# Feed-forward blocks of 512 columns instead of 1024 in the MLP of a hybrid decoder step

## The chip, the cores and the metric

The kernel runs on all eight cores of one Trainium2 chip. Each core works on its own data, with no exchange between cores: one of the eight prompt sequences (2048 tokens of 1024 values) and 16 of the 128 sample tokens. Every core holds all the weights it needs for that. The metric is the device time in microseconds (us) of the slowest core. The profile is that of one execution, on its slowest core, core 0.

## The reference, cut to what matters

One layer of a decoder. The first half (a pooling mixer and an RWKV-7 mixer behind a common input projection) is not touched. The second half is the MLP:

```python
D_MODEL = 1024; D_FF = 4 * D_MODEL
h2 = _rmsnorm(x, norm2_g)
x = x + (jnp.square(jax.nn.relu(h2 @ w_up)) @ w_down).astype(x.dtype)
...
y_prompt = _rmsnorm(hp, norm_f_g)      # the last norm, over the layer's output
y_sample = _rmsnorm(hs, norm_f_g)
```

w_up is 1024 x 4096 and w_down 4096 x 1024, both float32 in device memory. What is computed is h2 @ w_up, its relu, the square, the product with w_down, the sum with x, and the last norm.

## The kernel before

All instructions go through a recording class, Prog. Prog.op (line 112 emits) and Prog.dma (line 146) append to one list per engine, in the order in which the Python code runs, and put in the semaphore waits that the named tiles call for. Nothing is reordered: each engine works down its list, and an instruction that waits holds up everything behind it on its engine. All DMAs of the MLP are issued by SyncE (SP), in order too. A wait is kept per named tile: WUP and WDN are one name for each of their two buffers, actT has a name for each slice.

A first part (to about 1482 us of the profiled execution) does the mixers and leaves X1, the residual stream, in on-chip memory: 16 tiles of 128 tokens, and X1s with the 16 sample tokens. Then comes a barrier, and the MLP.

**Tiles.** FB is the block width: 1024 of the 4096 feed-forward columns, so nfb = 4 blocks. WUP (two buffers of 8 x FB per partition, bf16) holds a block's columns of w_up, WDN (two buffers) its rows of w_down. Each block comes in as 16 chunks of 128 x 1024 float32: 8 of w_up and 8 of w_down. A chunk is loaded into one of two staging buffers stgm, and cast to bf16 from there: w_up by VectorE, which multiplies by norm2's gain on the way (tensor_scalar into WUP), w_down by ScalarE (activation Copy into WDN). block_chunks returns for each chunk the pair (load, cast). The load of chunk k + 2 is recorded behind the cast of chunk k, whose staging buffer it takes.

**The prelude.** A loop over 17 token tiles (tcol): ScalarE copies the tile to xb16 (bf16, one buffer), TensorE transposes it in 8 pieces, VectorE copies the result into H2T (for the sample tile H2Ts). Behind each tile stand the cast of one chunk of block 0 and the load of the chunk two further on. In the profile these are xb<-X, ps<-CB,xb, H2T<-ps, and WUP<-stgm or WDN<-stgm.

**The blocks.** For each block fb, the loop over groups: four groups of 4 token tiles (512 tokens), and a fifth with the 16 sample tokens. A group has two phases on TensorE:

- up: for each slice fc of 128 columns, 8 matmuls into a bank of PSUM (ps<-H2T,WUP); ScalarE's relu into rl (one buffer); VectorE's square into actT[fc].
- down: for each token tile and each half dh of the output columns, one matmul per slice fc (ps<-WDN,actT), then VectorE's add into X1 with the row's norm factor (X<-ps,rs,X). The add reads the bank and X1, and writes X1.

So a prompt group is 64 + 64 matmuls of 512 columns, 8 relus and squares and 8 adds. There are 8 banks of PSUM, given out in turn.

**The next block's chunks.** At the head of groups 0 to 3 of a block stand four chunks of the next one: chunks 0 to 7 (casts on VectorE) at groups 0 and 1, chunks 8 to 15 (casts on ScalarE) at groups 2 and 3. The loads of chunks 0 and 1 stand at the head of the block.

**The last norm.** In the last block each token tile's two adds are followed by ScalarE's sum of squares (Square into xb16, and the accumulator read), Ln and Exp on statB, by VectorE's multiplication with the norm factor and the gain (X<-X,statB,GF), here called the normalisation, and by the store to y.

Of the kernel before, what the change touches and what calls it, by code (L numbers as in the profile page):

```python
# [6 lines left out]
F32, BF16 = mybir.dt.float32, mybir.dt.bfloat16  # L7
AF = mybir.ActivationFunctionType
ALU = mybir.AluOpType
# [3 lines left out]
D = 1024  # L13
# [271 lines left out]
def build_program():  # L285
# [19 lines left out]
    with es:  # L305
        P = Prog(nc, es)
        M = Mem(nc)
# [41 lines left out]
        G2 = lambda c: pcol[:, 46 + c:47 + c]  # L349

        try:
# [4 lines left out]
            stg = [M.alloc(f"stg{i}", [128, IN_W], F32) for i in range(2)]  # L356
            half = NCST // 2 + 1
            for i, (a, b) in enumerate([(0, min(IN_W, NCST)), (min(IN_W, NCST), NCST)]):
                if b <= a:
# [3 lines left out]
                     reads=[("stg", i)], writes=["CB"])  # L363
# [8 lines left out]
                 reads=["pcol"], writes=["pder"])  # L372
            P.op("dve", lambda e: e.tensor_scalar(out=pder[:, 14:18], in0=pcol[:, 26:30], scalar1=-1.0, scalar2=1.0, op0=ALU.mult, op1=ALU.add),
                 reads=["pcol"], writes=["pder"])
# [11 lines left out]
            stg = [M.alloc(f"stgw{i}", [128, IN_W], F32) for i in range(2)]  # L386
            for c in range(8):
# [3 lines left out]
                     lambda e, c=c, s=s: e.tensor_scalar(out=WIN[:, c, :], in0=stg[s][:, :], scalar1=G1(c), scalar2=None, op0=ALU.mult),  # L391
# [612 lines left out]
                raise _Stop()  # L1004
            P.barrier()
            M.release(mA)
            FB = 1024
            GF = M.alloc("GF", [128, D], F32)
            P.dma(GF[:], rows_d[2, :].partition_broadcast(128), writes=["GF"], sem="par")
            WUP = [M.alloc(f"WUP{i}", [128, 8, FB], BF16) for i in range(2)]  # L1010
            WDN = [M.alloc(f"WDN{i}", [128, 8, D], BF16) for i in range(2)]
            stg = [M.alloc(f"stgm{i}", [128, FB], F32) for i in range(2)]
            xb16 = M.alloc("xb16", [128, D], BF16)
            H2T = M.alloc("H2T", [128, 8, T], BF16)
            H2Ts = M.alloc("H2Ts", [128, 8, NS], BF16)
            rl = M.alloc("rl", [128, 512], BF16)
            actT = M.alloc("actT", [128, 8, 512], BF16)
            statB = M.alloc("statB", [128, 8], F32)
            P.op("pool", lambda e: e.memset(statB[:, 7:8], RMS_EPS), writes=[("statB", 7)])
            nfb = DFF // FB  # L1020
# [18 lines left out]
            def block_chunks(fb):  # L1039
                sl = fb % 2  # L1040
                out = []
                for k in range(16):
                    s_ = k % 2
                    if k < 8:
                        c = k
                        d = lambda s_=s_, c=c: P.dma(stg[s_][:, :], w_up_d[c * 128:(c + 1) * 128, fb * FB:(fb + 1) * FB], writes=[("stgm", s_)], sem=f"wm{s_}")
                        f = lambda s_=s_, c=c: P.op("dve", lambda e: e.tensor_scalar(out=WUP[sl][:, c, :], in0=stg[s_][:, :], scalar1=G2(c), scalar2=None, op0=ALU.mult),
                                                   reads=[("stgm", s_), "pcol"], writes=[("WUP", sl)])
                    else:
                        fc = k - 8  # L1050
                        r0 = fb * FB + fc * 128
                        d = lambda s_=s_, r0=r0: P.dma(stg[s_][:, :], w_dn_d[r0:r0 + 128, :], writes=[("stgm", s_)], sem=f"wm{s_}")
                        f = lambda s_=s_, fc=fc: P.op("act", lambda e: e.activation(out=WDN[sl][:, fc, :], in_=stg[s_][:, :], func=AF.Copy),
                                                     reads=[("stgm", s_)], writes=[("WDN", sl)])
                    out.append((d, f))
                return out
# [6 lines left out]
            for tcol in range(NTILE + 1):  # L1063
                npart = 128 if tcol < NTILE else NS
                xa, xk = xap(tcol)
                P.op("act", lambda e: e.activation(out=xb16[0:npart, :], in_=xa, func=AF.Copy), reads=[xk], writes=["xb16"])
                pb, pk = bank()
                pbb = pb[:].bitcast(BF16)
                for c in range(8):
                    P.op("pe", lambda e: e.transpose(out=pbb[:, c * 128:c * 128 + npart], in_=xb16[0:npart, c * 128:(c + 1) * 128], identity=identb[0:npart, 0:npart]),  # L1070
                         reads=["xb16", "CB"], writes=[pk], inc=(c == 7))
                dst = H2T[:, :, tcol * 128:(tcol + 1) * 128] if tcol < NTILE else H2Ts[:, :, 0:NS]
                P.op("dve", lambda e: e.tensor_copy(out=dst, in_=pbb.rearrange("p (c t) -> p c t", c=8)[:, :, 0:npart]),
                     reads=[pk], writes=[("H2T", tcol)])
                if tcol < 16:
                    blk0[tcol][1]()
                    if tcol + 2 < 16:
                        blk0[tcol + 2][0]()
            for fb in range(nfb):
                sl = fb % 2  # L1080
                nxt = block_chunks(fb + 1) if fb + 1 < nfb else None
                if nxt is not None:
                    nxt[0][0]()
                    nxt[1][0]()
                gi = 0
                for (t0, nt, npart) in groups:
                    ncols = nt * npart
                    hsrc = (lambda c: H2T[:, c, t0 * 128:t0 * 128 + ncols]) if npart == 128 else (lambda c: H2Ts[:, c, 0:NS])
                    hkeys = [("H2T", t0 + k) for k in range(nt)]
                    if nxt is not None and gi < 4:  # L1090
                        for kk_ in range(4 * gi, 4 * gi + 4):
                            nxt[kk_][1]()
                            if kk_ + 2 < 16:
                                nxt[kk_ + 2][0]()
                    gi += 1
                    for fc in range(8):
                        pb, pk = bank()
                        for c in range(8):
                            P.op("pe", lambda e: e.matmul(pb[:, 0:ncols], lhsT=WUP[sl][:, c, fc * 128:(fc + 1) * 128], rhs=hsrc(c), start=(c == 0), stop=(c == 7)),
                                 reads=[("WUP", sl)] + hkeys, writes=[pk], inc=(c == 7))  # L1100
                        P.op("act", lambda e: e.activation(out=rl[:, 0:ncols], in_=pb[:, 0:ncols], func=AF.Relu), reads=[pk], writes=["rl"])
                        P.op("dve", lambda e: e.tensor_tensor(out=actT[:, fc, 0:ncols], in0=rl[:, 0:ncols], in1=rl[:, 0:ncols], op=ALU.mult), reads=["rl"], writes=[("actT", fc)])
                    for k in range(nt):
                        tcol = t0 + k
                        xa, xk = xap(tcol)
                        for dh in range(2):
                            pb, pk = bank()
                            for fc in range(8):
                                P.op("pe", lambda e: e.matmul(pb[0:npart, :], lhsT=actT[:, fc, k * npart:(k + 1) * npart], rhs=WDN[sl][:, fc, dh * 512:(dh + 1) * 512], start=(fc == 0), stop=(fc == 7)),
                                     reads=[("actT", fc), ("WDN", sl)], writes=[pk], inc=(fc == 7))  # L1110
                            P.op("dve", lambda e: e.scalar_tensor_tensor(out=xa[:, dh * 512:(dh + 1) * 512], in0=pb[0:npart, :], scalar=rs2[0:npart, tcol:tcol + 1],
                                                                         in1=xa[:, dh * 512:(dh + 1) * 512], op0=ALU.mult, op1=ALU.add),
                                 reads=[pk, xk, "rs2"], writes=[xk])
                        if fb == nfb - 1:
                            P.op("act", lambda e: e.activation(out=xb16[0:npart, :], in_=xa, func=AF.Square, accum_out=statB[0:npart, 0:1]), reads=[xk], writes=["xb16", ("statB", 0)])
                            P.op("act", lambda e: e.activation(out=statB[0:npart, 1:2], in_=statB[0:npart, 0:1], func=AF.Ln, scale=1.0 / D, bias=statB[0:npart, 7:8]),
                                 reads=[("statB", 0), ("statB", 7)], writes=[("statB", 1)])
                            P.op("act", lambda e: e.activation(out=statB[0:npart, 2:3], in_=statB[0:npart, 1:2], func=AF.Exp, scale=-0.5), reads=[("statB", 1)], writes=[("statB", 2)])
                            P.op("dve", lambda e: e.scalar_tensor_tensor(out=xa, in0=xa, scalar=statB[0:npart, 2:3], in1=GF[0:npart, :], op0=ALU.mult, op1=ALU.mult),
                                 reads=[xk, ("statB", 2), "GF"], writes=[xk])  # L1120
                            if npart == 128:
                                P.dma(y_d[tcol * 128:(tcol + 1) * 128, :], xa, reads=[xk], sem=f"yo{tcol % 4}")
                            else:
                                P.dma(ys_d[:, :], xa, reads=[xk], sem=f"yo{tcol % 4}")
# [64 lines left out]
```

How the kernel before makes its waits and increments, by code:

```python
    def _flush(self, eng, keep_last):  # L77
        p = self.pend[eng]
        last = p.pop() if (keep_last and p) else None
        for sem, val in p:
            self.streams[eng].append(lambda e, sem=sem, val=val: e.wait_ge(sem, val))
        self.pend[eng] = []
        return last
# [27 lines left out]
        def emit(e, name=name, a=a, k=k, w=w, sem=(self.csem[eng] if inc else None)):  # L111
            ins = getattr(e, name)(*a, **k)
            if w is not None:
                ins = ins._wait_ge(w[0], w[1])
            if sem is not None:
                ins.then_inc(sem, 1)
# [28 lines left out]
        def emit(e, out=out, in_=in_, s=s, kw=kw, w=w):  # L145
            ins = e.dma_start(out=out, in_=in_, **kw)
            if w is not None:
                ins = ins._wait_ge(w[0], w[1])
            ins.then_inc(s, 16)
```

## Time and profile before

| | |
|---|---|
| time, median of 3 runs | 2028.47 us (2027.84 to 2029.81) |
| the profiled execution's own time | 2030.23 us |
| its span, first to last instruction (core 0; all cores 2005.1 to 2028.7) | 2028.7 us |
| TensorE busy over the span | 1179.3 us, 58% |
| VectorE busy | 937.5 us, 46% |
| ScalarE busy | 685.4 us, 34% |
| bytes moved by DMA | 75.35 MB |

The busy shares are means over stages that have little in common. In the mixers TensorE waits often, and its granted clock changes between half and full. In the MLP, from about 1491 us, the prelude has the DMA engines at work, and the blocks have TensorE busy nearly all the time. An engine's share over the whole span therefore says nothing of a change to the MLP. That takes the timelines of its three stages, prelude, blocks, and last block with the final norm.

A row of a timeline has the start and the length of an instruction in us from the span's start, its engine, the line (L112 for all, as Prog.op emits them), the operation, output and inputs, the shapes, how many are merged in the row, and in brackets how long the engine had been idle before it and what ended that.

### The profile page before, as it was taken

What the parts mean: (1) busy time and instruction counts of PE and PEld (TensorE: products, weight loads), DVE (VectorE), ACT (ScalarE), POOL (GpSimd) and SP (SyncE); (2) the same over time, 40 slices, a digit from 0 to 9 for tenths busy, and PEclk for the clock granted to TensorE, in tenths of its full rate; (3) what the DMA queues carried; (4) which work ended last, traced back from release to release, by engine and by line L of the source; (5) the groups of instructions that cost most, each with busy time, mean ns of one, the idle gap of its engine ahead of it and who ended that gap; (6) DMA issues with size and microseconds to landing.
All of it is one profiled execution on the core that took longest, in us unless ns stands there. A gap on an engine that the chain in (4) does not pass through costs nothing.

```text
span 2028.7 us, 21913 instructions; the slowest of 8 cores (2005.1 to 2028.7 us)
## 1 busy us (share of the span) xinstructions
PE 1179.3 (58%) x8406; PEld 700.6 (35%) x8406; DVE 937.5 (46%) x1713; ACT 685.4 (34%) x1427; POOL 123.0 (6%) x132
## 2 busy tenths in 40 slices
PE   0111154464464564464465465465437999999997
PEld 0010033333343333333333333334323444444443
DVE  2213636546536536536536536636633334343354
ACT  0121043443443443443443343344323312222243
POOL 0000111011011001001001001001000000000000
PEclk9955576686786687687687687676667999999998
DMA  6631100000000000000000000000044312121011
GB/s 203 192 129 41 53 0 1 1 1 1 1 1 1 1 0 1 1 1 1 1 0 1 1 1 1 1 1 1 1 116 125 105 62 84 42 84 63 22 73 74
DMA packets 23122, 75.35 MB, mean 37 GB/s; under 512 B 4236, under 2 KB 5274, under 8 KB 21850
## 3 DMA queue, kind: packets, MB, share of 16 engines
q1 hardware_dynamic: 23018, 73.96, 11.5%
q8 instruction: 66, 1.08, 0.2%
q14 instruction: 38, 0.31, 0.1%
HBM read 62.85 MB, written 11.56 MB: 37 GB/s over the span
## 4 chain that ended last, share of the span: by engine, by line
PE 42%; DVE 23%; ACT 21%; DMA 9%; issue 4%; SPq 0%; DVEq 0%; ACTq 0%
PE ps L112 42%; ACT L L112 5%; ACT RN L112 3%; DVE Yw L112 3%; ACT hnb L112 2%; ACT UA L112 2%; DMA stgm<-w_up 2%; DVE ART L112 2%; DMA stgw<-w_in 1%; ACT E L112 1%; DVE gst L112 1%; ACT L112 1%; ACT rl L112 1%; DVE L L112 1%; DVE KA L112 1%
## 5 line engine op out<-in xcount | busy, mean ns | idle before, releaser
L112 PE MATMUL ps<-WDN,actT 128*128 128x512 bf16 (+1 forms) x1088 | 244.2, 382 | 6.0 <-DVE actT L112 5.1
L112 PE MATMUL ps<-H2T,WUP 128*128 128x512 bf16 x1024 | 226.1, 382 | 0.0
L112 ACT ACTIVATE L<-ps 128x512 bf16<-128x512 f32 x192 | 113.4, 599 | 203.7 <-PE ps L112 203.7
L112 ACT ACTIVATE rl<-ps 128x512 bf16<-128x512 f32 (+1 forms) x160 | 82.2, 514 | 274.9 <-PE ps L112 213.0
L112 PE MATMUL ps<-hT,WIN 128*128 128x257 bf16 (+1 forms) x1040 | 154.3, 318 | 2.2 <-ACT SG L112 2.2
L112 PEld LDWEIGHTS ps<-WDN,actT 128*128 128x128 bf16 (+1 forms) x1088 | 104.8, 97 | 140.8 <-DVE actT L112 19.7
L112 DVE TENSOR_TENSOR Q<-ps,Q 128x512 bf16<-128x512 f32 x192 | 131.0, 689 | 28.3 <-PE ps L112 25.4
L112 PEld LDWEIGHTS ps<-H2T,WUP 128*128 128x128 bf16 x1024 | 100.5, 98 | 123.1 <-issue 4.6
L112 PE MATMUL ps<-CB,Yo 128*128 128x128 bf16 (+1 forms) x68 | 10.0, 300 | 224.5 <-DVE Yo L112 224.5
L112 DVE SCALAR_TENSOR_TENSOR X<-ps,rs,X 128x512 f32<-128x512 f32 x128 | 96.0, 750 | 95.8 <-PE ps L112 95.4
L112 PEld LDWEIGHTS ps<-hT,WIN 128*128 128x128 bf16 x1040 | 114.6, 121 | 43.5 <-ACT SG L112 4.5
L112 PE MATMUL ps<-Q,L 128*128 128x128 bf16 x768 | 84.6, 241 | 67.3 <-ACT L L112 65.6
L112 PE MATMUL ps<-KK,honesf 128*128 128x256 f32 (+1 forms) x72 | 37.3, 615 | 148.1 <-ACT KK L112 148.1
L112 PE MATMUL ps<-UA,L 128*128 128x128 bf16 x640 | 104.4, 255 | 28.4 <-DVE L L112 28.4
L112 DVE TENSOR_TENSOR actT<-rl 128x512 bf16<-128x512 bf16 (+1 forms) x160 | 59.7, 373 | 124.2 <-ACT rl L112 124.2
L112 PE MATMUL ps<-L,UA 128*128 128x128 bf16 x768 | 114.4, 249 | 0.0
L112 PE MATMUL ps<-CB,hnb 128*128 128x128 bf16 (+1 forms) x136 | 16.9, 303 | 145.9 <-ACT hnb L112 145.9
L112 PEld LDWEIGHTS ps<-UA,L 128*128 128x128 bf16 x640 | 74.7, 117 | 34.2 <-DVE L L112 34.2
L112 PEld LDWEIGHTS ps<-Q,L 128*128 128x128 bf16 x768 | 51.5, 104 | 98.8 <-DVE UA L112 45.8
L112 PEld LDWEIGHTS ps<-CB,Yo 128*128 128x128 bf16 (+1 forms) x68 | 5.7, 129 | 231.2 <-DVE Yo L112 231.2
L112 PEld LDWEIGHTS ps<-L,UA 128*128 128x128 bf16 x768 | 82.9, 114 | 0.0
L112 DVE CAST UA<-ps 128x512 bf16<-128x512 f32 x80 | 55.3, 692 | 57.6 <-PE ps L112 57.6
(203 smaller groups left out, 2055.0 us busy)
## 6 DMA issues: line engine op xcount, KB each, us to landing
stgm<-w_up SPq DMA_DIRECT2D x32, 512.0 KB, 4.7
stgm<-w_down SPq DMA_DIRECT2D x32, 512.0 KB, 4.2
stgw<-w_in SPq DMA_DIRECT2D x8, 1152.0 KB, 6.8
X<-x SPq DMA_DIRECT2D x16, 512.0 KB, 13.9
y<-X SPq DMA_DIRECT2D x16, 512.0 KB, 2.6
stgw<-w_out SPq DMA_DIRECT2D x8, 512.0 KB, 4.2
S0q<-swkv SPq DMA_DIRECT2D x8, 256.0 KB, 2.9
wkv_s<-S1q SPq DMA_DIRECT2D x8, 256.0 KB, 2.0
```

Of the source, the lines that this page charges most:

```text
L112: ins = getattr(e, name)(*a, **k)
```

## The change

The block width goes from 1024 to 512 columns, and what follows from it is written with two new numbers: NFC = FB // 128 = 4 slices in a block, and NCH = 8 + NFC = 12 chunks. There are now 8 blocks. A chunk of w_up has 128 x 512 values (256 KB instead of 512 KB, rows of 2 KB), a chunk of w_down keeps 128 x 1024. The groups take three chunks each at their head instead of four. Each down product sums 4 slices instead of 8, so X1 is read and written twice as often. The number and size of the matmuls stay.

```diff
-            FB = 1024
+            FB = 512
+            NFC = FB // 128
+            NCH = 8 + NFC
...
-            WDN = [M.alloc(f"WDN{i}", [128, 8, D], BF16) for i in range(2)]
-            stg = [M.alloc(f"stgm{i}", [128, FB], F32) for i in range(2)]
+            WDN = [M.alloc(f"WDN{i}", [128, NFC, D], BF16) for i in range(2)]
+            stg = [M.alloc(f"stgm{i}", [128, D], F32) for i in range(2)]
...
-            actT = M.alloc("actT", [128, 8, 512], BF16)
+            actT = M.alloc("actT", [128, NFC, 512], BF16)
...
-                if tcol < 16:
+                if tcol < NCH:
                     blk0[tcol][1]()
-                    if tcol + 2 < 16:
+                    if tcol + 2 < NCH:
                         blk0[tcol + 2][0]()
...
                     if nxt is not None and gi < 4:
-                        for kk_ in range(4 * gi, 4 * gi + 4):
+                        for kk_ in range(3 * gi, min(3 * gi + 3, NCH)):
                             nxt[kk_][1]()
-                            if kk_ + 2 < 16:
+                            if kk_ + 2 < NCH:
                                 nxt[kk_ + 2][0]()
                     gi += 1
-                    for fc in range(8):
+                    for fc in range(NFC):
...
-                            for fc in range(8):
+                            for fc in range(NFC):
...
```

In the order of the engines' lists this shows as follows. ScalarE before, from block 0's groups 0 and 1 (16 relus) to the sample group: rl is the relu's output, WDN the next block's buffer, x8 eight in a row.

```order
L112 ACTIVATE rl_133<-ps 128x512 x16
L112 ACTIVATE WDN_85_127<-stgm_86_128 128x1024
L112 ACTIVATE WDN_85_127<-stgm_87_129 128x1024
L112 ACTIVATE WDN_85_127<-stgm_86_128 128x1024
L112 ACTIVATE WDN_85_127<-stgm_87_129 128x1024
L112 ACTIVATE rl_133<-ps 128x512 x8
```

The same place now, groups 0 to 3 and the sample group.

```order
L112 ACTIVATE rl_133<-ps 128x512 x8
L112 ACTIVATE WDN_85_127<-stgm_86_128 128x1024
L112 ACTIVATE rl_133<-ps 128x512 x4
L112 ACTIVATE WDN_85_127<-stgm_87_129 128x1024
L112 ACTIVATE WDN_85_127<-stgm_86_128 128x1024
L112 ACTIVATE WDN_85_127<-stgm_87_129 128x1024
L112 ACTIVATE rl_133<-ps 128x512 x4
L112 ACTIVATE rl_133<-ps 128x16 x4
```

Of the four w_down casts one now stands alone ahead of group 2's relus, and three ahead of group 3's, where before four stood ahead of each.

VectorE before, groups 0 and 1 of a block: the casts of w_up into WUP, the squares into actT, the adds into X.

```order
L112 TENSOR_SCALAR WUP_83_125<-stgm_86_128,pcol_49 128x1024
L112 TENSOR_SCALAR WUP_83_125<-stgm_87_129,pcol_49 128x1024
L112 TENSOR_SCALAR WUP_83_125<-stgm_86_128,pcol_49 128x1024
L112 TENSOR_SCALAR WUP_83_125<-stgm_87_129,pcol_49 128x1024
L112 TENSOR_TENSOR actT_134<-rl_133 128x512 x8
L112 SCALAR_TENSOR_TENSOR X_1_43<-ps,rs_9_51,X_1_43 128x512 x8
```

VectorE now, groups 0 to 2.

```order
L112 TENSOR_SCALAR WUP_83_125<-stgm_86_128,pcol_49 128x512
L112 TENSOR_SCALAR WUP_83_125<-stgm_87_129,pcol_49 128x512
L112 TENSOR_SCALAR WUP_83_125<-stgm_86_128,pcol_49 128x512
L112 TENSOR_TENSOR actT_134<-rl_133 128x512 x4
L112 SCALAR_TENSOR_TENSOR X_1_43<-ps,rs_9_51,X_1_43 128x512 x8
L112 TENSOR_SCALAR WUP_83_125<-stgm_87_129,pcol_49 128x512
L112 TENSOR_SCALAR WUP_83_125<-stgm_86_128,pcol_49 128x512
L112 TENSOR_SCALAR WUP_83_125<-stgm_87_129,pcol_49 128x512
L112 TENSOR_TENSOR actT_134<-rl_133 128x512 x4
L112 SCALAR_TENSOR_TENSOR X_1_43<-ps,rs_9_51,X_1_43 128x512 x8
L112 TENSOR_SCALAR WUP_83_125<-stgm_86_128,pcol_49 128x512
L112 TENSOR_SCALAR WUP_83_125<-stgm_87_129,pcol_49 128x512
```

The casts of a block's w_up are spread over three groups, three, three and two, ahead of four squares each; the eight adds of a group stay eight.

## Rows read from the trace of the kernel before

**Rows 1.** Timeline of ScalarE in the prelude, copies of tiles 0, 8 and sample:
```profile
1491.48 1.06 ACT L112 ACTIVATE xb<-X 128x1024 bf16<-128x1024 f32 x1 [9.50 <-DMA wkv_p<-Yw]
...
1508.93 1.06 ACT L112 ACTIVATE xb<-X 128x1024 bf16<-128x1024 f32 x1 [1.12 <-PE ps L112]
...
1540.42 1.04 ACT L112 ACTIVATE xb<-X1s 16x1024 bf16<-16x1024 f32 x1
```

**Rows 2.** Timeline of VectorE in the prelude, two casts that waited for loads:
```profile
1497.84 0.75 DVE L112 TENSOR_SCALAR WUP<-stgm,pcol 128x1024 bf16<-128x1024 f32 x1 [3.48 <-DMA stgm<-w_up]
...
1503.79 0.75 DVE L112 TENSOR_SCALAR WUP<-stgm,pcol 128x1024 bf16<-128x1024 f32 x1 [3.33 <-DMA stgm<-w_up]
```

**Rows 3.** Busy time in block 1: stretch, length, engines, clock, DMA share, GB/s:
```profile
1662.00:1780.00 118.00, 116.91 (x593) 52.78 (x592) 46.01 (x82) 28.81 (x48) 0.00 (x0) 1.00 0.23 72
```

**Rows 4.** Timeline of TensorE: first phase, one later, sample group, two block starts:
```profile
1541.89 16.47 PE L112 MATMUL ps<-H2T,WUP 128*128 128x512 bf16 x64
...
1600.79 13.98 PE L112 MATMUL ps<-H2T,WUP 128*128 128x512 bf16 x64
1614.60 13.98 PE L112 MATMUL ps<-WDN,actT 128*128 128x512 bf16 x64
...
1656.04 1.76 PE L112 MATMUL ps<-H2Ts,WUP 128*128 128x16 bf16 x64
...
1662.15 13.99 PE L112 MATMUL ps<-H2T,WUP 128*128 128x512 bf16 x64
...
1898.39 13.99 PE L112 MATMUL ps<-H2T,WUP 128*128 128x512 bf16 x64
```

**Rows 5.** Timeline of VectorE in the last block: add, normalisations, first and eighth square:
```profile
1943.57 0.75 DVE L112 SCALAR_TENSOR_TENSOR X<-ps,rs,X 128x512 f32<-128x512 f32 x1 [1.04 <-PE ps L112]
1946.10 1.28 DVE L112 SCALAR_TENSOR_TENSOR X<-X,statB,GF 128x1024 f32<-128x1024 f32 x1 [1.78 <-ACT statB L112]
...
1959.64 1.28 DVE L112 SCALAR_TENSOR_TENSOR X<-X,statB,GF 128x1024 f32<-128x1024 f32 x1 [1.78 <-ACT statB L112]
1960.84 0.41 DVE L112 TENSOR_TENSOR actT<-rl 128x512 bf16<-128x512 bf16 x1
...
1968.45 0.43 DVE L112 TENSOR_TENSOR actT<-rl 128x512 bf16<-128x512 bf16 x1 [0.66 <-ACT rl L112]
...
2014.89 1.28 DVE L112 SCALAR_TENSOR_TENSOR X<-X,statB,GF 128x1024 f32<-128x1024 f32 x1 [1.78 <-ACT statB L112]
```

**Rows 6.** Groups by shape, VectorE: count, busy us, mean ns, idle before:
```profile
L112 DVE CAST GLO<-stgw 128x512 bf16<-128x512 f32 x1 | 0.4, 427 | 1.1 <-DMA stgw<-g_lora_up 1.1
```

**Rows 7.** DMA issues of the page: count, KB each, median us to landing:
```profile
stgm<-w_up SPq DMA_DIRECT2D x32, 512.0 KB, 4.7
...
S0q<-swkv SPq DMA_DIRECT2D x8, 256.0 KB, 2.9
```

**Rows 8.** The tile S0q, into which the eight 256 KB loads of swkv go:
```profile
DMA to landing us min/median/max: 2.7/2.9/4.0
```

**Rows 9.** Timeline of ScalarE, group 2 of block 0: last relu, w_down casts:
```profile
1614.91 0.60 ACT L112 ACTIVATE rl<-ps 128x512 bf16<-128x512 f32 x1 [1.13 <-PE ps L112]
1615.41 2.14 ACT L112 ACTIVATE WDN<-stgm 128x1024 bf16<-128x1024 f32 x2
1620.76 1.06 ACT L112 ACTIVATE WDN<-stgm 128x1024 bf16<-128x1024 f32 x1 [3.22 <-DMA stgm<-w_down]
```

**Rows 10.** Timeline of VectorE: group 2's last square, a sample group's first and last:
```profile
1615.54 0.42 DVE L112 TENSOR_TENSOR actT<-rl 128x512 bf16<-128x512 bf16 x1 [1.30 <-ACT rl L112]
...
1656.98 0.16 DVE L112 TENSOR_TENSOR actT<-rl 128x16 bf16<-128x16 bf16 x1
...
1659.88 0.17 DVE L112 TENSOR_TENSOR actT<-rl 128x16 bf16<-128x16 bf16 x1 [0.25 <-ACT rl L112]
```

**Rows 11.** Busy time by microsecond near the end, columns as in rows 3:
```profile
2010.00:2011.00 1.00, 0.28 (x11) 0.18 (x8) 0.62 (x1) 0.32 (x2) 0.00 (x0) 1.00 0.00 0
...
2014.00:2015.00 1.00, 0.00 (x0) 0.00 (x0) 0.11 (x1) 0.87 (x5) 0.00 (x0) 0.79 0.00 0
```

More of the change, by code:

```diff
@@ L1041, in block_chunks @@
                 out = []
-                for k in range(16):
+                for k in range(NCH):
                     s_ = k % 2
@@ L1045, in block_chunks @@
                         c = k
-                        d = lambda s_=s_, c=c: P.dma(stg[s_][:, :], w_up_d[c * 128:(c + 1) * 128, fb * FB:(fb + 1) * FB], writes=[("stgm", s_)], sem=f"wm{s_}")
-                        f = lambda s_=s_, c=c: P.op("dve", lambda e: e.tensor_scalar(out=WUP[sl][:, c, :], in0=stg[s_][:, :], scalar1=G2(c), scalar2=None, op0=ALU.mult),
+                        d = lambda s_=s_, c=c: P.dma(stg[s_][:, 0:FB], w_up_d[c * 128:(c + 1) * 128, fb * FB:(fb + 1) * FB], writes=[("stgm", s_)], sem=f"wm{s_}")
+                        f = lambda s_=s_, c=c: P.op("dve", lambda e: e.tensor_scalar(out=WUP[sl][:, c, :], in0=stg[s_][:, 0:FB], scalar1=G2(c), scalar2=None, op0=ALU.mult),
                                                    reads=[("stgm", s_), "pcol"], writes=[("WUP", sl)])
@@ L1107, in build_program @@
                             pb, pk = bank()
-                            for fc in range(8):
-                                P.op("pe", lambda e: e.matmul(pb[0:npart, :], lhsT=actT[:, fc, k * npart:(k + 1) * npart], rhs=WDN[sl][:, fc, dh * 512:(dh + 1) * 512], start=(fc == 0), stop=(fc == 7)),
-                                     reads=[("actT", fc), ("WDN", sl)], writes=[pk], inc=(fc == 7))
+                            for fc in range(NFC):
+                                P.op("pe", lambda e: e.matmul(pb[0:npart, :], lhsT=actT[:, fc, k * npart:(k + 1) * npart], rhs=WDN[sl][:, fc, dh * 512:(dh + 1) * 512], start=(fc == 0), stop=(fc == NFC - 1)),
+                                     reads=[("actT", fc), ("WDN", sl)], writes=[pk], inc=(fc == NFC - 1))
                             P.op("dve", lambda e: e.scalar_tensor_tensor(out=xa[:, dh * 512:(dh + 1) * 512], in0=pb[0:npart, :], scalar=rs2[0:npart, tcol:tcol + 1],
```

## Prediction

> **What bounds the kernel now.** I read the stretches first, then TensorE's timeline, then the engines beside it. The change touches only what runs after 1491 us. There the kernel has three stages.
>
> The prelude (1491 to 1542 us) transposes the 17 token tiles while the 16 chunks of weight block 0 come in. Up to tile 8 ScalarE's copies follow each other every (1508.93 - 1491.48) / 8 = 2.18 us, but the last one starts at 1540.42, where that rhythm alone would have had it at 1491.48 + 16 x 2.18 = 1526.4 [rows 1]. The rest is waiting for chunks: VectorE's casts come in pairs, one pair every 1503.79 - 1497.84 = 5.95 us [rows 2]. So the prelude is bound by loading.
>
> Blocks 0 to 2 are bound by TensorE: in the 118 us of block 1 it is busy for 116.9 at a granted clock of 1.00, VectorE for 46.0 [rows 3]. A phase of 64 matmuls takes 1614.60 - 1600.79 = 13.81 us, 0.216 us each [rows 4]. Blocks 0 to 2 take 1898.39 - 1541.89 = 356.5 us, 2.5 of which are the half clock at the start (64 matmuls in 16.47 where the same take 13.99 later) [rows 4].
>
> The last block, 1898.39 to the span's end at 2028.7, takes 130.3 us and is nearly even between TensorE (2 x 13.81 a group) and VectorE: from one group's first square to the next, VectorE needs 8 squares, a wait, two adds and four normalisations.
>
> **Work that only changes its shape.** The matmuls keep their number and size, and their cadence sets an ideal 8 x 32 x 0.216 = 55.3 us of prompt work in a block of 512 columns. The adds into X double (8 in each group of half the matmuls). One takes 0.75 us [rows 5], and in the down phase one falls due every 4 x 0.216 = 0.86 us, so they stay hidden, with 0.11 to spare; without that cover each would cost its 0.75. The up casts become 64 of 512 columns. For one I take 0.43 us, from a cast of the same shape [rows 6].
>
> **The prelude shortens: -11.6 us.** Its chunks are 8 of 256 KB and 4 of 512 KB, not 16 of 512 KB. A 512 KB chunk of w_up lands 4.7 us after its issue, and the trace's 256 KB loads of the same row length in 2.9 (median; 2.7 to 4.0) [rows 7, 8]. A pair's cycle is then about 2.9 + 0.43 + 0.3 = 3.6. The first cast has 0.5 MB less ahead of it: 1496.2 (estimate, between 1495 and 1497.8). Chunk 6 is cast at 1507.0; chunk 8 is issued at 1507.4. A w_down chunk is cast 4.3 us after its staging buffer was free (1615.41 + 1.06 to 1620.76) [rows 9], so at 1511.7. Chunk 10, in the same buffer, follows at 1517.1, chunk 11 at 1519.1, the copy of tile 12 at 1520.1, and four more at 2.18 put the last copy at 1528.8 instead of 1540.42. The bounds are -14.0 (rhythm alone) and 0. The up phase of block 0 starts at 1541.89 - 11.6 = 1530.3.
>
> **Each group's change of phase now waits: about 0.75 us.** After an up phase the last relu starts 0.31 us after the next phase's first matmul (1614.91 against 1614.60), its square 0.63 later and lasts 0.43 [rows 4, 9, 10]: the last slice of actT is there 1.37 us after the change of phase. With 8 slices its matmul falls due at 7 x 0.216 = 1.51, so nothing waits. With 4 it falls due at 3 x 0.216 = 0.65: TensorE waits 0.72 and a few hundredths for the semaphore, 0.75.
>
> **The chunk loads of a group now stand before a phase half as long.** VectorE reaches the next group's casts 0.94 us after the change of phase (as with the first square at 1656.98 against 1656.04) [rows 4, 10]. In groups 0 and 1, two chunks are there and the third was issued only when the first was cast: 0.94 + 0.43 + 2.9 + 0.43 = 4.7 us to the first square. The four squares follow every (1968.45 - 1960.84) / 7 = 1.09 us [rows 5], so the fourth starts at 7.96 instead of 6.91 + 0.94 = 7.85: a wait of 0.86. With the slowest landing, 4.0, it is 1.96.
>
> Group 2 is worse. Its third chunk is the first of w_down, whose cast sits in ScalarE's queue ahead of that group's four relus, and it is issued only when chunk 6 was cast: 0.94 + 0.43 + 4.3 + 0.97 (the next instruction after a cast) + 0.63 + 3 x 1.09 + 0.43 = 10.96, where the fourth slice falls due at 6.91 + 0.65 = 7.56: TensorE waits 3.4. In group 3 the three casts run in the down phase before it, as the kernel before has them throughout; 0.75 remains. Together 0.86 + 0.86 + 3.4 + 0.75 = 5.87 a block.
>
> **The sample groups.** Their chain goes by VectorE's squares, every (1659.88 - 1656.98) / 7 = 0.41 us [rows 10]; eight of them and two short down phases take 1662.15 - 1656.04 = 6.11 [rows 4]. With four: 0.94 + 3 x 0.41 + 0.22 to the last slice, 5 matmuls, 0.1 more as the same sum needs for the 6.11: 3.6. One block: 55.3 + 5.87 + 3.6 = 64.7 (all but the last); seven: 452.9, and 2.5 for the half clock at the start.
>
> **The last block becomes VectorE's.** A token tile's two adds, its norm on ScalarE and the normalisation behind it come every (1959.64 - 1946.10) / 3 = 4.51 us whatever TensorE does [rows 5]: 2.53 from the second add to the normalisation, 1.20 from there to what follows it. Four tiles are 18 us, where a group's two phases are now 13.8. Group 0: adds at 8.7 and 9.6, normalisations at 12.1 and three times 4.51 later, next group's squares at 26.9. Then per group: 3.69 for four squares, 0.4 to 0.7 for the matmul, 0.86 to 1.73 to the second add (clock 1.00 or half), 2.53, 13.53, 1.20: 22.2 to 23.4, and I take 22.8. The last normalisation starts at 26.9 + 2 x 22.8 + 21.6 = 94.1. Behind it come 2028.7 - 2014.89 = 13.8 us now [rows 5], less four squares (1.66) and four matmuls (0.86): 11.3. The block takes 105.4 us, for half of the work that took 130.3.
>
> **The clock.** From 2010.3 to 2014.8 us TensorE did almost nothing, and the granted clock went from 1.00 to 0.50 within slice 2014 [rows 11]. The sample groups, with a matmul of 0.22 every 0.41, left it at 1.00 [rows 3]. Group 2's wait lasts 4.0 us with three matmuls of 0.22 in it, between the two. One fall costs what block 0 pays at its start, 16.47 - 13.99 = 2.5 us [rows 4]. I count five falls in seven blocks: 12.4, with 0 and 17.4 as ends.
>
> **The sum.** 1530.3 + 2.5 + 452.9 + 105.4 = 2091.1, and 12.4 for the clock: 2103.5 against this execution's span of 2028.7, so +74.8. Its own time was 2030.23, 1.5 more than its span, and the median of the runs 2028.47; on the median the sum gives 2103.
>
> **Rivals.** (1) *The clock holds* in group 2: 2103 - 12.4 = 2091. For it: the wait is shorter than the one that let the clock fall. Against: it is closer to that than to the sample groups.
>
> (2) *Half the bytes don't land sooner.* If a 256 KB chunk takes 4.0 us, the slowest of its kind [rows 8], 14 groups wait 1.1 more (15.4) and the prelude's three pairs lose 3.3: 2122. For it: the eight cores load at the same time. Against: the median of 2.9. The Trainium skill (DMA: Bandwidth & Descriptors, section "Anatomy of one DMA — SWDGE (gpsimd) path") says that a transfer pays about 2.0 us whatever its size, plus its bytes at 436 GB/s, measured on a path that this kernel doesn't use; by it, as an estimate, halving a chunk saves 0.6 us, a chunk would land after 4.1, and the sum would be some 2123. By that rule this rival is the forecast; the rows (4.7 against 2.9) save three times as much.
>
> (3) *The last block stays with TensorE*, if adds and norms of different tiles overlap: a block like the others and a short tail, 1530.3 + 2.5 + 8 x 64.7 + 5 + 12.4 = 2068. Against: VectorE's queue is in order and sat 1.8 us before each normalisation.
>
> (4) *Faster: TensorE never waits.* Place: the change of phase. If the last slice were always there in time, eight blocks would take 8 x (55.3 + 2.6) + 2.5 = 465.7 behind a start at 1530.3, with some 14 of tail: 2010. It decides from waits of under 18 us in all; 28 waits of 0.75 alone are 21, and the last block speaks against it too.
>
> (5) *No change*: gains and losses cancel; no sum here comes near.
>
> **How the numbers follow.** Forecast 0.51, (1) 0.27, (2) 0.13, (3) 0.04, (4) 0.03, (5) 0.02. The range takes in the forecast, (1) and (2) with a few us for the prelude's and the group waits' bounds: 2085 to 2124; outside lie (3), (4), (5) and the ends of the others. A measurement tells some 0.2% from no change: faster 0.03, within 0.02, slower 0.95.
>
> **What would show it.** The last copy of the prelude near 1529; TensorE idle before the down phases by 0.7 to 0.9 us and in every third group of a block by 3 to 4 us, released by actT; blocks of 65 to 67 us; in the last block groups of 22 to 23 us with VectorE's normalisations 4.5 us apart and TensorE idle for some 8 us in each. The prediction is wrong if ScalarE's first w_down cast doesn't hold the relus, if the chunks of groups 0 and 1 land after more than 3 us, or if the last block's groups take 16 us or less.

## The result, and the profile after

The kernel with blocks of 512 columns takes 2100.64 us (median) against 2028.75 before, a ratio of 1.036 (95% interval 1.032 to 1.041): 72 us slower, where 2103 had been predicted. The profiled execution took 2102.54 us, its slowest core (core 4) 2100.7. Executions in which one die ran at a lower clock than the other are left out of the ratios, though not of the medians, here and below.

Where the 72 us lie shows on TensorE. First the costliest groups of instructions on the page of the changed kernel (count, busy us, mean ns, idle before them and what ended most of it):

```profile
L112 PE MATMUL ps<-WDN,actT 128*128 128x512 bf16 (+1 forms) x1066 | 271.2, 398 | 64.5 <-DVE actT L112 62.4
L112 PE MATMUL ps<-H2T,WUP 128*128 128x512 bf16 x1000 | 226.9, 382 | 1.8 <-DVE H2Ts L112 0.3
L112 DVE SCALAR_TENSOR_TENSOR X<-ps,rs,X 128x512 f32<-128x512 f32 x256 | 192.0, 751 | 50.3 <-PE ps L112 46.4
```

The first of these groups on the page before:

```profile
L112 PE MATMUL ps<-WDN,actT 128*128 128x512 bf16 (+1 forms) x1088 | 244.2, 382 | 6.0 <-DVE actT L112 5.1
```

TensorE was idle for 64.5 us before down matmuls instead of 6.0, 62.4 of it until a slice of actT was there. The down matmuls also kept it busy 27 us longer (271.2 against 244.2); some of that is the half clock shown below. The adds are twice as many at the same 0.75 us each, and cost VectorE 96 us more. But the experiments show that this total isn't what the 72 us come from.

The same place in block 0, groups 2 and 3, in the timeline of TensorE (start, length, x matmuls in the row, in brackets the idle time before; a count can fall a little short, as a few matmul records are missing):

```profile
1564.25 7.07 PE L112 MATMUL ps<-H2T,WUP 128*128 128x512 bf16 x31
1571.16 0.38 PE L112 MATMUL ps<-WDN,actT 128*128 128x512 bf16 x1
1572.09 0.39 PE L112 MATMUL ps<-WDN,actT 128*128 128x512 bf16 x1 [0.55 <-DVE actT L112]
1573.18 0.39 PE L112 MATMUL ps<-WDN,actT 128*128 128x512 bf16 x1 [0.70 <-DVE actT L112]
1574.27 8.12 PE L112 MATMUL ps<-WDN,actT 128*128 128x512 bf16 x29 [0.70 <-DVE actT L112]
1582.22 7.07 PE L112 MATMUL ps<-H2T,WUP 128*128 128x512 bf16 x31
1589.13 0.81 PE L112 MATMUL ps<-WDN,actT 128*128 128x512 bf16 x3
1590.56 6.43 PE L112 MATMUL ps<-WDN,actT 128*128 128x512 bf16 x28 [0.62 <-DVE actT L112]
```

Both phases of a group were one row without a gap before [rows 4]. Now group 3 waits once, for its last slice: the fourth matmul starts 1590.56 - 1589.13 = 1.43 us after the first, where three matmuls fill 0.65, so 0.78 are lost. Group 2 waits for three slices, 1574.27 - 1571.16 = 3.11 for three matmuls, so 2.46 are lost, and the 29 that follow took 8.12 us instead of 6.43.

Why group 2's slices are late is in ScalarE's timeline:

```profile
1568.94 1.06 ACT L112 ACTIVATE WDN<-stgm 128x1024 bf16<-128x1024 f32 x1 [11.47 <-DMA stgm<-w_down]
1569.91 0.58 ACT L112 ACTIVATE rl<-ps 128x512 bf16<-128x512 f32 x1
1570.98 0.60 ACT L112 ACTIVATE rl<-ps 128x512 bf16<-128x512 f32 x1 [0.49 <-DVE actT L112]
1572.07 0.60 ACT L112 ACTIVATE rl<-ps 128x512 bf16<-128x512 f32 x1 [0.49 <-DVE actT L112]
1573.15 0.60 ACT L112 ACTIVATE rl<-ps 128x512 bf16<-128x512 f32 x1 [0.49 <-DVE actT L112]
...
1584.15 0.60 ACT L112 ACTIVATE rl<-ps 128x512 bf16<-128x512 f32 x1 [4.83 <-PE ps L112]
```

The lone w_down cast came at 1568.94, 4.7 us after the up phase had begun, because its chunk wasn't there, and the four relus stood behind it: the first ran 5.66 us after the phase's first matmul (1569.91 against 1564.25), where in group 3, with no cast ahead of it, the first runs after 1.93 (1584.15 against 1582.22). Their squares then alternate with them over the single rl, every 1.09 us, and the down phase can go no faster. A second buffer for rl was not tried.

The clock of that wait, by microsecond on the same core (stretch, length, busy time of PE, PEld, DVE, ACT and POOL, granted clock, DMA share, GB/s):

```profile
1571.00:1572.00 1.00, 0.54 (x3) 0.09 (x1) 0.39 (x1) 0.57 (x1) 0.00 (x0) 1.00 0.95 291
1572.00:1573.00 1.00, 0.39 (x1) 0.10 (x1) 0.34 (x2) 0.60 (x1) 0.00 (x0) 1.00 0.59 234
1573.00:1574.00 1.00, 0.39 (x1) 0.10 (x1) 0.34 (x2) 0.85 (x2) 0.00 (x0) 1.00 0.00 0
1574.00:1575.00 1.00, 0.73 (x3) 0.34 (x4) 0.52 (x2) 0.97 (x2) 0.00 (x0) 0.76 0.00 0
1575.00:1576.00 1.00, 1.00 (x4) 0.33 (x3) 0.45 (x1) 0.78 (x1) 0.00 (x0) 0.50 0.34 90
```

It fell from 1.00 (2.4 GHz) to 0.50 (1.2 GHz) just as TensorE had its work back.

In the last block the limit is VectorE's queue. Its timeline from group 0's adds to group 1's first square reads:

```profile
2005.63 1.29 DVE L112 SCALAR_TENSOR_TENSOR X<-X,statB,GF 128x1024 f32<-128x1024 f32 x1 [1.84 <-ACT statB L112]
2006.84 1.53 DVE L112 SCALAR_TENSOR_TENSOR X<-ps,rs,X 128x512 f32<-128x512 f32 x2
2010.15 1.29 DVE L112 SCALAR_TENSOR_TENSOR X<-X,statB,GF 128x1024 f32<-128x1024 f32 x1 [1.78 <-ACT statB L112]
...
2019.17 1.28 DVE L112 SCALAR_TENSOR_TENSOR X<-X,statB,GF 128x1024 f32<-128x1024 f32 x1 [1.78 <-ACT statB L112]
2020.37 0.42 DVE L112 TENSOR_TENSOR actT<-rl 128x512 bf16<-128x512 bf16 x1
```

and TensorE in the same stretch:

```profile
2007.95 7.07 PE L112 MATMUL ps<-H2T,WUP 128*128 128x512 bf16 x32
2020.85 0.61 PE L112 MATMUL ps<-WDN,actT 128*128 128x512 bf16 x1 [5.82 <-DVE actT L112]
...
2032.53 7.07 PE L112 MATMUL ps<-H2T,WUP 128*128 128x512 bf16 x31
```

and the stretch of group 2's down phase, columns as above:

```profile
2047.00:2056.00 9.00, 8.52 (x30) 3.40 (x30) 4.62 (x6) 2.41 (x6) 0.00 (x0) 0.70 0.15 60
```

The normalisations come every 4.51 us as before [rows 5], each after 1.8 us in which VectorE only waits for ScalarE. The next group's squares stand behind the last of them, so TensorE is idle for 5.8 us (4.5 to 4.7 in the next two groups), and the clock is low in the down phase behind it (a mean of 0.70 in the stretch shown). One group takes 2032.53 - 2007.95 = 24.6 us, the next two 23.7 each.

Beyond the profiled core: the first part of the kernel, which is the same code, ended between 1465 and 1501 us depending on core and execution. Below, "the MLP" is therefore measured from ScalarE's first copy of the prelude to the core's end. It is 534 to 537 us on the eight cores before and 600 to 609 after.

### The profile page after: what moved, and what is told of

Its sections match the earlier page's. It is cut to its first block, busy times and chain, and to the rows that moved or that the text cites. A ratio compares the mean times of both kernels' runs of the same rounds, so it can differ in the third digit from the quotient of the medians.

```text
span 2100.7 us, 22112 instructions; the slowest of 8 cores (2076.9 to 2100.7 us)
## 1 busy us (share of the span) xinstructions
PE 1201.6 (57%) x8336; PEld 704.6 (34%) x8406; DVE 1044.2 (50%) x1881; ACT 684.6 (33%) x1427; POOL 123.0 (6%) x132
## 4 chain that ended last, share of the span: by engine, by line
PE 36%; DVE 25%; ACT 23%; DMA 10%; issue 6%; DVEq 0%; SPq 0%; ACTq 0%
PE ps L112 36%; ACT L L112 5%; ACT RN L112 3%; DVE Yw L112 3%; ACT rl L112 2%; ACT hnb L112 2%; DVE actT L112 2%; DVE X L112 2%; ACT UA L112 2%; DMA stgm<-w_up 2%; DMA stgm<-w_down 2%; ACT xb L112 2%; DVE ART L112 2%; DMA stgw<-w_in 2%; ACT E L112 1%
## 5 line engine op out<-in xcount | busy, mean ns | idle before, releaser
L112 PE MATMUL ps<-WDN,actT 128*128 128x512 bf16 (+1 forms) x1066 | 271.2, 398 | 64.5 <-DVE actT L112 62.4
L112 DVE SCALAR_TENSOR_TENSOR X<-ps,rs,X 128x512 f32<-128x512 f32 x256 | 192.0, 751 | 50.3 <-PE ps L112 46.4
L112 PE MATMUL ps<-Q,L 128*128 128x128 bf16 x768 | 85.4, 242 | 66.4 <-ACT L L112 64.7
L112 PE MATMUL ps<-KK,honesf 128*128 128x256 f32 (+1 forms) x72 | 37.3, 615 | 146.5 <-ACT KK L112 146.5
L112 DVE CAST UA<-ps 128x512 bf16<-128x512 f32 x80 | 55.3, 692 | 58.8 <-PE ps L112 58.8
```

Of the source, the lines that this page charges most:

```text
L112: ins = getattr(e, name)(*a, **k)
```

## The experiments

The theory, **A**: three chains of in-order waits make the loss, and each can be taken away without changing the amount of work. They are the late chunk loads, the last slice due after three matmuls, and the normalisation that holds VectorE's queue. The rivals: **B**, VectorE's doubled adds are the bound, and **C**, the loads themselves are too slow.

### The normalisation behind the next tile's adds (e1_late)

On the 512 kernel. The two instructions of a tile's end, the multiplication and the store, are recorded after the next tile's two adds:

```diff
+                            while late:
+                                late.pop(0)()
...
-                            P.op("dve", lambda e: e.scalar_tensor_tensor(out=xa, in0=xa, scalar=statB[0:npart, 2:3], ...
...
+                            def norm(xa=xa, xk=xk, npart=npart, tcol=tcol):
+                                P.op("dve", lambda e: e.scalar_tensor_tensor(out=xa, in0=xa, scalar=statB[0:npart, 2:3], ...
...
+                            late.append(norm)
+            while late:
+                late.pop(0)()
```

> The changed kernel (512 columns), with one thing moved: in the last block the normalisation of a token tile stands on VectorE behind the adds of the next tile, so VectorE doesn't sit idle for ScalarE's norm. The work is the same. Theory A (three in-order chains: the last norm, the held relus, the last slice of actT): the last block's groups go from 23.4 us to about 15.5, the block from 107 to some 75, and the time from 2101 to 2069 (2062 to 2077). Theory B (VectorE's added 107 us of busy time are the loss, wherever they stand): no change, 2101. Theory C (the loads of half the size are the loss): no change, 2101.

Measured: 2065.64 us, ratio to before 1.020 (1.0182 to 1.0218). The last block took 78 to 79 us on the eight cores instead of 107. VectorE's timeline in its first group:

```profile
1998.40 1.28 DVE L112 SCALAR_TENSOR_TENSOR X<-X,statB,GF 128x1024 f32<-128x1024 f32 x1
1999.60 1.53 DVE L112 SCALAR_TENSOR_TENSOR X<-ps,rs,X 128x512 f32<-128x512 f32 x2
2001.05 1.28 DVE L112 SCALAR_TENSOR_TENSOR X<-X,statB,GF 128x1024 f32<-128x1024 f32 x1
```

The bracket of 1.8 us before each normalisation is gone, and they come 2.65 us apart. VectorE does the same instructions, so the doubled adds aren't what the last block lost by. B and C had both expected no change.

### Three staging buffers (e2_stages)

On the 512 kernel. Each chunk's load is issued three casts ahead instead of two:

```diff
-            stg = [M.alloc(f"stgm{i}", [128, D], F32) for i in range(2)]
+            stg = [M.alloc(f"stgm{i}", [128, D], F32) for i in range(3)]
...
-                            if kk_ + 2 < NCH:
-                                nxt[kk_ + 2][0]()
+                            if kk_ + 3 < NCH:
+                                nxt[kk_ + 3][0]()
...
```

> The changed kernel, with three staging buffers instead of two, so that each load is issued three casts ahead and a group's third chunk is there when its cast comes. Theory A: in groups 0 to 2 of a block TensorE waits 0.75 us as in group 3, not 1.05, 1.05 and 2.9; the clock no longer falls there; the prelude goes to ScalarE's rhythm (3.7 us less). In all 15 + 4 + 6 + 4 = 29 us less: 2072 (2066 to 2080). Theory B: only the prelude's part, 2097. Theory C: all waits of TensorE in the blocks go, the 0.75 us too, 2050.

Measured: 2070.04 us, ratio 1.0223 (1.0203 to 1.0244). Blocks 1 to 6 took 61.8 to 62.2 us on the eight cores, where they had varied from 63.5 to 68.1; block 0, which begins at half clock, took 63.9 to 64.6 instead of 65.0 to 69.1. TensorE's timeline in a group 2 and the beginning of its group 3:

```profile
1563.32 0.81 PE L112 MATMUL ps<-WDN,actT 128*128 128x512 bf16 x3
1564.75 6.43 PE L112 MATMUL ps<-WDN,actT 128*128 128x512 bf16 x29 [0.62 <-DVE actT L112]
1571.02 7.07 PE L112 MATMUL ps<-H2T,WUP 128*128 128x512 bf16 x32
```

Group 2 now waits as group 3 does, and the clock no longer falls. C is wrong as the whole cause: a wait of 0.78 per group stays that no load has a part in, while the loads themselves landed no sooner (3.1 and 4.7 us after issue, 2.9 and 3.7 without the third buffer). The bytes are the same, only issued earlier. The prelude came down too, from 38 to 40 us to 36.5 to 38.

### Two output halves in turn (e3_dh)

On the 512 kernel. For the first token tile of a group the eight matmuls alternate between the two halves of the output, so that the last slice falls due after six matmuls instead of three:

```diff
+                        pbs = [bank(), bank()]
+                        todo = [(dh, fc) for fc in range(NFC) for dh in range(2)] if k == 0 else [(dh, fc) for dh in range(2) for fc in range(NFC)]
+                        for dh, fc in todo:
...
```

> The changed kernel, with one order of matmuls changed: for the first token tile of each group TensorE alternates between the two halves of the output columns (two banks open), so that the last slice of actT falls due after 6 matmuls (1.30 us) and not after 3 (0.65). Theory A: 0.63 us less in each of 28 groups and 0.6 in each sample group, 22 us in all: 2079 (2073 to 2086), with TensorE's wait before the last slice down to 0.1 us in group 3. Theories B and C: no change, 2101.

Measured: 2063.31 and 2064.04 us, ratio 1.0193 (1.0169 to 1.0218). Blocks 1 to 6 took 61 to 63 us. TensorE's timeline, groups 2 and 3 of block 0:

```profile
1561.40 0.61 PE L112 MATMUL ps<-WDN,actT 128*128 128x512 bf16 x2 [0.17 <-DVE actT L112]
1562.49 0.61 PE L112 MATMUL ps<-WDN,actT 128*128 128x512 bf16 x2 [0.48 <-DVE actT L112]
1563.58 0.60 PE L112 MATMUL ps<-WDN,actT 128*128 128x512 bf16 x2 [0.48 <-DVE actT L112]
1564.67 5.79 PE L112 MATMUL ps<-WDN,actT 128*128 128x512 bf16 x26 [0.48 <-DVE actT L112]
1570.29 7.07 PE L112 MATMUL ps<-H2T,WUP 128*128 128x512 bf16 x32
1577.19 7.21 PE L112 MATMUL ps<-WDN,actT 128*128 128x512 bf16 x32
```

Group 3's down phase is one row again. Group 2 still waits for the same late squares, but six matmuls run in the wait, not three, and the clock held in the blocks of all eight cores: the rest of such a phase took 5.79 us throughout. That is more than the theory asked: the MLP became about 29 us shorter, not 22. The falls of the clock that it no longer has are most of the difference: in the changed kernel the eight cores have 30 of them, 1.4 to 2.3 us each, some 6 us a core. The same stretch as above, by microsecond:

```profile
1562.00:1563.00 1.00, 0.52 (x3) 0.11 (x2) 0.42 (x1) 0.54 (x1) 0.00 (x0) 1.00 0.95 348
1563.00:1564.00 1.00, 0.52 (x3) 0.11 (x2) 0.43 (x1) 0.51 (x2) 0.00 (x0) 1.00 0.09 33
1564.00:1565.00 1.00, 0.52 (x3) 0.21 (x3) 0.42 (x1) 1.00 (x2) 0.00 (x0) 1.00 0.00 0
1565.00:1566.00 1.00, 1.00 (x7) 0.42 (x5) 0.87 (x2) 0.97 (x2) 0.00 (x0) 1.00 0.00 0
```

### All three, on both widths (e4_all, e5_before_all)

> The changed kernel with all three edits: late normalisation, three staging buffers, alternating halves. Theory A: start of block 0 some 3.7 us earlier, seven blocks of about 59 us, a last block of some 75: 2020 (2012 to 2030), level with or below the kernel before (2028). Theory B: 2097. Theory C: 2050.

Measured: 2018.79 us, ratio 0.9971 (0.9956 to 0.9985). Blocks 1 to 6 took 58.8 us, the last 77.7, the MLP about 528.5: 76 us less than the changed kernel, where the change had cost some 70. The single savings of the MLP (29, 24 and 29) sum to some 82; e2 and e3 both contain the clock of group 2, and e2 2 us of prelude. So the three chains are the whole loss and a little more, with all of the doubled adds still in place. That settles it against B as the cause of the loss.

VectorE is not free in the last block, though. Its timeline between the last two prompt groups:

```profile
1981.70 1.53 DVE L112 SCALAR_TENSOR_TENSOR X<-ps,rs,X 128x512 f32<-128x512 f32 x2
1983.15 1.28 DVE L112 SCALAR_TENSOR_TENSOR X<-X,statB,GF 128x1024 f32<-128x1024 f32 x1
1985.56 0.42 DVE L112 TENSOR_TENSOR actT<-rl 128x512 bf16<-128x512 bf16 x1 [1.13 <-ACT rl L112]
```

Adds and normalisations now follow each other without a gap, and the next group's relus stand on ScalarE behind the last tile's statistics. Groups 1 to 3 take 15.3 to 16.0 us each, where their matmuls need 13.8. By these rows the adds are part of what bounds the last block's groups, and the relus' wait is a fourth one in a queue; no run took either away.

> The kernel before (1024 columns) with the same three edits: late normalisation, three staging buffers, alternating halves. If the three chains are what 512 columns lose by, they are nearly absent here and the edits gain little in the blocks: 118.1 to about 115 a block (1.5 of chunk waits, 1.5 of the sample group), the last block 130 to about 121, the prelude 49 to about 41. About 25 us below the kernel before, ratio 0.988 (0.983 to 0.993), so some 18 us faster than 512 columns with the same edits. Rival: with the chains cured the narrow blocks win by their half first block, so that this one is slower than that, ratio 0.998 or more.

The same three edits on the kernel before. Measured: 2007.49 us, ratio 0.9885 (0.987 to 0.9901), the fastest of all. TensorE in 118 us of its blocks, to be set against 116.91 in [rows 3]:

```profile
1660.00:1778.00 118.00, 118.00 (x604) 54.11 (x602) 47.21 (x85) 29.41 (x49) 0.00 (x0) 1.00 0.23 78
```

Its MLP takes some 514 us against 528.5 with 512 columns and the same cures: narrower blocks stay behind by 14 us. The last 1024 columns make 12.3 of it (124.2 against 58.8 + 77.7), nearly half of it in groups 1 to 3 of the last block, as shown above; the others make 5.4 (six blocks of 58.8 against three of 115.8), and the prelude gives back about 3.

### What each cure is worth on 1024 columns (e7_before_late, e8_before_stages)

> The kernel before with the late normalisation alone. There a group of the last block is TensorE's (27.6 us against some 27.1 of VectorE's), so the groups stay at 27.6 and only the tail behind the last down phase shrinks: the last block from 130 to about 122, 8 us in all (ratio 0.996, 0.994 to 0.998), against 29 us that the same edit gave with 512 columns. Rival: if the chain of adds and norms held TensorE there too, as much as 20 us.

The late normalisation alone, on the kernel before: 2026.34 us, ratio 0.9979 (0.9967 to 0.9992). The last block fell from 130 to 125 or 126 us, by 4 to 5 where the 512 kernel gained 28. Some 8 had been expected. The groups kept their 27.6 us, as TensorE's phases of 13.8 us covered the chain of norms there; the gain lies behind the last of them.

> The kernel before with three staging buffers alone. If the prelude waits for the latency of loads in pairs, a third one in flight shortens it from 49 to some 41 us, and the blocks lose their 1.5 us of chunk waits: 12 us less, ratio 0.994 (0.991 to 0.997). If it is bound by the bytes (184 GB/s in the prelude), the prelude stays and 4 to 5 us come from the blocks, ratio 0.998; then the shorter prelude of 512 columns came from its half bytes and not from its shorter loads.

Three staging buffers alone, on the kernel before: 2017.68 us, ratio 0.9932 (0.9914 to 0.995). The prelude took 40 to 42 us on the eight cores instead of 48 to 51, though it loads the same 16 chunks of 512 KB. The rate in the prelude before and here, columns as above:

```profile
1495.00:1535.00 40.00, 13.19 (x104) 9.78 (x102) 13.90 (x21) 18.41 (x19) 0.00 (x0) 0.50 0.64 191
```

```profile
1500.00:1530.00 30.00, 12.38 (x96) 9.24 (x96) 14.17 (x22) 19.30 (x20) 0.00 (x0) 0.50 0.74 236
```

Three chunks on the way bring 236 GB/s instead of 191, although each lands later (5.2 us after issue, 4.7 before). The prelude was bound by waiting for a pair of loads, as [rows 2] had it. A third buffer saves nearly as much there (some 8 us) as halving the chunks did (10).

### Blocks of 256 columns (e6_256)

The changed kernel with FB = 256 and nothing else, one execution.

> The changed kernel with blocks of 256 columns: 16 blocks, 2 slices, 10 chunks. Theory A: the cover of the adds is gone (one falls due every 2 x 0.216 = 0.43 us and takes 0.75), so VectorE's queue bounds every group: 8 adds of 0.77, two squares, the casts and their loads make some 11 us in groups 0 and 1, 13 to 14 in group 2, 8 in group 3, where TensorE's work is 6.9: blocks of some 47 us (35 of 61 before, halved: 30), a last block of some 94, about 2330 (2250 to 2420). Rival: a fixed cost for each block (72 us for four more blocks, so 144 for eight more): 2245 or less.

Measured: 2360.29 us. A block took 46.6 to 50 us and the last 93 to 95; theory A had 47 and 94. Here the adds can be a limit of their own, as VectorE's timeline shows in group 3's down phase, which takes TensorE some 3.5 us when nothing holds it:

```profile
1726.60 5.88 DVE L112 SCALAR_TENSOR_TENSOR X<-ps,rs,X 128x512 f32<-128x512 f32 x8 [0.49 <-PE ps L112]
1732.39 0.16 DVE L112 TENSOR_TENSOR actT<-rl 128x16 bf16<-128x16 bf16 x1
```

Eight adds run without a gap between them, and the sample group's squares wait behind them. At 512 columns the adds of a down phase had a gap of 0.18 us before each pair. Theory B describes this phase, but not the 512 kernel. It isn't shown for the rest of this one either: over the fifteen blocks before the last VectorE is busy for 459 of 725 us, and TensorE's longest waits (up to 4.7 us) are for the first slice of groups 1 and 2.

## Why the prediction was right, step by step

The predicted span was 2103.5; it was 2100.7. Term by term, on core 4:

- **Start of block 0**: predicted 1530.3, measured 1532.29. The first part ended 0.34 us later than in the profiled execution before, the copies of the prelude took 38.6 us (from 1491.82 to 1530.40) instead of 37.3, and the first up phase waited 0.33 for the last tile. So the prelude gained 10.4 us, not 11.6. The rhythm and the step in the middle came much as worked out, and each piece was a little late.
- **The landing of a 256 KB chunk**: taken as 2.9 us from another tile's loads [rows 8]. The page after has exactly that, and rival (2) falls:

```profile
stgm<-w_up SPq DMA_DIRECT2D x64, 256.0 KB, 2.9
```

The estimate of 4.1 us drew on the Trainium skill (DMA: Bandwidth & Descriptors, section "Anatomy of one DMA — SWDGE (gpsimd) path"): the 4.7 of a whole chunk less the 0.6 that half of its bytes take at 436 GB/s. This trace doesn't agree: halving a chunk saved 1.8 us. Taken whole, with its fixed 2.0 us, the same rule of the Trainium skill gives, as an estimate, 2.6 us for 256 KB and 3.2 for 512 KB, which fits the short loads (2.9) better than the long ones (4.7); taken so, it doesn't speak for rival (2).

- **The waits in a group**: 0.86 for groups 0 and 1, 3.4 for group 2, 0.75 for group 3. Measured, as time in which no matmul could start: about 1.05, 2.9 (2.46 to 3.54) and 0.78. Group 2's cast of w_down came sooner, as its chunks landed 3.7 us after issue (4.2 before), and the casts of 128x512 took 0.48 to 0.49 us instead of the 0.43 of [rows 6], which delays groups 0 and 1. The errors cancel: blocks without a fall of the clock took 64.3 to 64.9 us, predicted 64.7.
- **The clock**: predicted five falls of 2.5 us, 12.4 in all. This is the term that was mis-sized. On core 4 the clock fell in four of seven blocks, and the 29 matmuls behind group 2's wait took 8.12, 7.84, 8.12 and 7.94 us instead of 6.43: 6.3 in all. Block 0's first phase, from which the price was taken [rows 4], begins at half clock. Here the clock fell at the end of the wait or after it, so that less work ran at half speed. On all eight cores it fell in 30 of 56 such phases. Forecast and rival (1) each had half of the truth.
- **The last block**: predicted 105.4, measured 107.4. The step of 4.51 us per tile held to the hundredth. From first square to first square, as the prediction counts them, the groups took 23.4 us each: the end of its 22.2 to 23.4 that stands for half clock, and not the 22.8 that it put into the sum. TensorE, idle for 4.5 to 5.8 us before each of their down phases, began them at a low clock (a mean of 0.70 in group 2's). Rival (3) falls for the kernel as it is. e1 shows what it would have taken.
- **Rival (4)**, the faster one, rested on the last slice being always there in time. e4 is the closest thing to it: 2018.79 us where the rival had said 2010.

The errors: 2.0 (start) - 6.1 (clock) - 0.7 (blocks) + 2.0 (last block) = -2.8. Without their signs they are 10.8 us. So the mechanisms were as forecast, but it is partly luck that the total came so close.

The change also shortened the prelude as it should: 10 of the 82 us lost in the blocks came back there.

## What to carry to other kernels

Before a block is made narrower, list what happens once per change of phase: the chain from the last product of one phase to the first that needs it, the loads issued two steps ahead, the instruction that waits in a shared queue. Each costs the same per change, and its cover shrinks with the width. Compare them with the shorter phase, not with the share of busy time. If a narrower block loses, first look for an order or one more buffer that takes the wait away, and then try the same on the wide block: here this made the wide one 1.2% faster than it was.

## What the runs showed of the hardware

- **The clock.** Two waits of about the same length ended differently. With one matmul per wait for a slice (the changed kernel) the clock fell to 0.50 in 30 of 56 such phases on the eight cores, four of seven on core 4, and in the others it stayed at 1.00. With two (e3) it fell in none of 56. What decides between equal waits was not tried.
- **Loads.** A third load on the way made each load slower and all of them together faster (5.2 instead of 4.7 us, 236 instead of 191 GB/s).
- **The first part's length.** The same instructions before the MLP ended up to 36 us apart between cores and executions, which is half of the effect studied here. For a change behind them, the part from its own first instruction is the better measure.
